# Prompt attention: VectorE's maximum of a big unit behind the next turn's copy of transposes

### What does this kernel compute?

```python
def _attn_block(q_lat, q_pe, q_pos, ckv, kpe, k_pos):
    s = (jnp.einsum('bqhl,bkl->bhqk', q_lat, ckv) + jnp.einsum('bqhr,bkr->bhqk', q_pe, kpe))
    mask = (k_pos[None, :] <= q_pos[:, None])[None, None]
    s = jnp.where(mask, s * MLA_SCALE, NEG_INF)
    p = jax.nn.softmax(s, axis=-1).astype(ckv.dtype)
    return jnp.einsum('bhqk,bkl->bqhl', p, ckv)
```

### Which lines change?

In turn `u`, VectorE took the maximum of unit `u + 3` at the end of every turn. Now an odd turn takes none, and an even turn takes two: that of the big unit `u + 2`, after the copy of transposes and, each fourth turn, the multiplication of outputs, and before the reciprocals; and then that of the small unit `u + 3`, as before. The big unit's maximum is so moved from before the odd turn's drain and the next even turn's copy to behind them. The other engines' lists are unchanged.

```diff
                         copies(u)
                     if u and u % 4 == 0:
                         output(u // 4 - 1)
+                    if u >= 2 and u % 2 == 0 and u + 2 < NU:
+                        maxima(u + 2)
                     if u % 4 == 2:
                         reciprocals(u // 4)
-                    if u + 3 < NU:
+                    if u % 2 == 0 and u + 3 < NU:
                         maxima(u + 3)
                     if v in step_at and p + 1 < PAIRS and STEPS[step_at[v]] == "D":
                         drain(p + 1, step_at[v])
```

### Where does the old version spend its time?

How to read it: one execution, slowest core, us unless ns; L and a number is a source line. 1 busy time by engine, 2 the same in 40 slices (tenths; PEclk the granted TensorE clock), 3 DMA queues, 4 the chain that set the end, 5 groups by cost and what they waited for, 6 DMA issues and landing times. The chain is left out here.

```text
span 3203.5 us, 51156 instructions
## 1 busy us (share of the span) xinstructions
PE 3000.2 (94%) x21190; PEld 2656.4 (83%) x21190; DVE 1744.6 (54%) x2823; ACT 943.1 (29%) x1554; POOL 246.8 (8%) x282
## 2 busy tenths in 40 slices
PE   6988898998999999999979889989899999999998
PEld 5975465668999999999979655666599999999998
DVE  4847566553454545544567656655535455445454
ACT  4124454552311111111231335545423111111113
POOL 3000002530000000000030000034200000000000
PEclk8987899998999999999989869999999999999999
DMA  4121102762111111111031220047421212111211
GB/s 105 40 45 39 38 5 79 250 203 69 34 53 41 46 54 46 55 40 40 23 49 41 42 60 11 25 154 230 145 61 34 60 41 60 41 41 40 60 30 70
DMA packets 226583, 207.96 MB, mean 65 GB/s; under 512 B 50260, under 2 KB 195796, under 8 KB 226148
## 3 DMA queue, kind: packets, MB, share of 16 engines
q1 hardware_dynamic: 200744, 119.38, 13.7%
q0 software_dynamic: 25600, 85.11, 8.6%
HBM read 193.58 MB, written 11.05 MB: 64 GB/s over the span
## 5 line engine op out<-in xcount | busy, mean ns | idle before, releaser
L189 PE MATMUL ps<-streamH,upH 128*128 128x344 f32 x2112 | 449.0, 321 | 6.5 <-issue 5.2
L189 PE MATMUL ps<-streamH,upL 128*128 128x344 f32 x2112 | 447.3, 320 | 0.0
L189 PE MATMUL ps<-streamL,upH 128*128 128x344 f32 x2112 | 445.9, 319 | 0.0
L2334 ACT ACTIVATE upH<-hc 128x1024 fp32r<-128x1024 f32 x88 | 93.3, 1061 | 967.8 <-PE ps L189 967.8
L189 PEld LDWEIGHTS ps<-streamH,upH 128*128 128x128 f32 x2112 | 354.5, 188 | 8.8 <-issue 6.6
L189 PEld LDWEIGHTS ps<-streamH,upL 128*128 128x128 f32 x2112 | 356.0, 188 | 0.0
L189 PEld LDWEIGHTS ps<-streamL,upH 128*128 128x128 f32 x2112 | 352.7, 188 | 0.0
L2498 DVE TENSOR_TENSOR xT<-xT,ps 128x1032 f32<-128x1032 f32 x176 | 216.0, 1228 | 227.5 <-PE ps L189 227.5
L458 PE MATMUL ps<-inH,inW 128*128 128x344 f32 (+1 forms) x1248 | 239.6, 328 | 37.7 <-DVE inW L544 37.7
L2459 DVE TENSOR_TENSOR hc<-ps,rstd 128x1032 f32<-128x1032 f32 x44 | 54.2, 1233 | 370.2 <-PE ps L189 370.2
L458 PEld LDWEIGHTS ps<-inH,inW 128*128 128x128 f32 (+1 forms) x1248 | 202.4, 186 | 47.3 <-DVE inW L544 39.2
(11 more groups left out here) (482 smaller groups left out, 4701.1 us busy)
## 6 DMA issues: line engine op xcount, KB each, us to landing
hc<-in_w_ffn_in SPq DMA_DIRECT2D x88, 512.0 KB, 4.0
hc<-in_w_ffn_out SPq DMA_DIRECT2D x44, 512.0 KB, 3.7
big<-in_w_in SPq DMA_DIRECT2D x22, 512.0 KB, 3.9
stream_raw<-in_w_out SPq DMA_DIRECT2D x16, 512.0 KB, 4.0
big<-in_x_prompt SPq DMA_DIRECT2D x2, 2048.0 KB, 10.0
out_y_prompt<-big SPq DMA_DIRECT2D x8, 512.0 KB
scratch_y<-hc SPq DMA_DIRECT2D x16, 136.0 KB, 3.2
scratch_u<-wring SPq DMA_DIRECT2D x4, 516.0 KB, 3.1
```

The costliest lines, as they stand in the source:

```text
L189: last = pe.matmul(self.ps[:, bank + n, 0:NCOL], w, x[:, n * NCOL:(n + 1) * NCOL], start=(k == 0 and i == 0), stop=(k == len(terms) - 1 an ...
L2334: act.activation(upH[u][:, :, :], raw[u], ACT.Copy).then_inc(g_wh[u], 1)
```

### What were the times without the change?

| what | value |
|---|---|
| time, median of 3 runs | 3202.15 us (3199.1 to 3204.58) |
| profiled execution, its own time | 3205.19 us |
| its span | 3203.5 us |
| TensorE matmul busy | 3000.2 us (94%) |
| VectorE busy | 1744.6 us (54%) |
| ScalarE busy | 943.1 us (29%) |
| VectorE's copies of transposes (line 1704) | 64, median 692 ns |
| VectorE's reductions to a maximum (line 1687) | 128, 291 to 1225 ns |

### What did the forecast say?

It took TensorE as the busy engine in the prompt attention, fed by VectorE; +29 + 6 - 14 = +21 us, taken as 18, gave 3220 us, 8 times in 10 between 3203 and 3234.

### Did it help?

New time over old: 1.0094, so slower.

The kernel became slower: 3232.5 us (median of 4 runs, 3228.2 to 3236.9) against 3203.0 us (3199.1 to 3204.6), a ratio of 1.0094 with a 95% interval of 1.0075 to 1.0113. That is 29.5 us more. The profiled execution has a span of 3227.7 us.

A forecast was written before the change was run, and what follows sets the result against it.

The forecast's parts named there:

- The chain: Prompt attention, even turns: VectorE's copy, then maximum, ScalarE's exponential, its drain, then TensorE, which loses some 0.9 us.
- The loss in the first three pairs of heads: Six even turns in each of three pairs lose 0.8 us on average: 14.4 us a layer, 29 in two.
- The single turn that was worked out: Turn with two blocks after it: ScalarE's drain ends near 422.6, TensorE came at 421.80, loses some 0.9 us.
- VectorE's own drains behind the maximum: Even turns of three pairs: VectorE's drains also stand behind the maximum, counted within the 0.8 us average per turn.
- The copy's gain: TensorE's wait for the copy of transposes is saved: 7.1 us a layer, 14 us in two layers.
- the last pair: Pair without drains: three turns have the next exponential late by about 1 us, 6 us in two layers.
- the discount from 21 to 18 us: Whole kernel: the sum of +21 us taken as 18, as some stalls may overlap waits already there.
- The strongest way to the other side: Drains and exponential have unseen slack, losses vanish, all 14 us gained: 3188 us; faster by over 0.2% had 0.12.
- The rival: Even turns: VectorE's copy, two maxima, reciprocals and a drain in a row make reciprocals and drains late; no chance given.

### Why was the prediction right in its direction and short in its size?

The main cause of the 29.5 us is that the exponential of each big unit starts later. ScalarE needs the unit's maximum for it. Before, VectorE took that maximum while it would have waited for TensorE's transposes anyway; after, it waits for the transposes, copies them, and takes the maximum only then. In the first layer's loop the exponentials' wait for a maximum went from 3.4 to 43.2 us. With the exponential made free of the maximum (which leaves out the softmax of big units), the same VectorE order cost 6.5 us in place of 29.5 (3207.2 against 3200.6 us, the same edit in both kernels); and the kernel before with the exponential alone made to start later, VectorE's order untouched, took 3226.7 us, 25.6 us more.

The prediction said slower, 3220 us with a range of 3203 to 3234; the time was 3232.5 us. Turns are counted from the start of each pair of heads, 0 to 15; a quarter is the four turns up to a product with the values.

- The chain was read rightly: copy, maximum, exponential, ScalarE's drain, TensorE. For a turn with the reciprocals it gave 2.8 us from the transposes to the exponential; the trace after shows 2.69. VectorE could indeed not start the copy earlier there, since it waits for TensorE.
- The loss in the first three pairs of heads was sized well, with some luck. It was put at 14.4 us a layer, as six turns in each pair by 0.8 us. Taken between products with the values, the stretches of the first layer that grew did so by 14.1 us in all, 1.7 us of it by a fall of TensorE's clock that was not in the sum, so 12.4 us without it. The single turn that was worked out was put too high: 0.9 us were expected (its own numbers, 422.6 less 421.80, give 0.8), TensorE's wait at the product was 0.40 us, and the stretch to the next big unit's transposes grew by 0.62. The six turns made up for it because more than half of their loss had the other cause that the prediction named beside the chain, VectorE's own drains behind the maximum: from big unit to big unit they grew by 11.7 us a layer, in turns 0, 2, 4, 6, 8 and 10, and 6.3 us of these, in turns 0, 6 and 8, stay when the exponential is freed from the maximum. (They are 17 turns a layer and not 18, as the change leaves the very first turn alone.)
- The copy's gain was sized right in these pairs and wrong in the last. TensorE's wait for the copy of transposes was to be saved, 7.1 us a layer. In each of the first three pairs the last quarter, whose big turn before the product has no drain, shrank by 1.4 us, 4.3 us a layer; 2.8 us were so left to the last pair.
- The term that was mis-sized most is the last pair. It was to lose "about 1 us" in three turns and get the rest of the copy's gain, so nearly nothing in the sum. It lost in four turns, by 1.30, 1.17, 1.03 and 1.76 us from one big unit's transposes to the next, and 0.6 us ahead of the first of them; the turns between them got back only 0.7 us in all, in part because ScalarE's other copies of transposes come behind the late exponential in its list and TensorE's products with the values waited for those (2.7 us from 365 to 575 us, 0.3 before). Net 5.1 us a layer, 10 in two layers. With the change left out of the last pair the kernel took 3222.7 us, 9.8 us less, and 4.5 of the 5.1 us were back in its trace.
- The fall of the clock, 1.7 us a layer in the traced execution, was in no term, and the discount from 21 to 18 us, for stalls that might overlap waits that are there already, was the wrong way. Sum as it was found, per layer: 12.4 + 5.1 + 1.7 - 4.3 = 14.9 us.
- The strongest way to the other side, slack that hides the losses and leaves 14 us of gain, came only in some turns. In the last pair the exponentials had next to none (1.54 us late, 1.30 us lost in its first turn). In the first three pairs turn 6 had it: with the exponential alone made late it began 3.62 us after the transposes where it had been 1.41, and the turn took 7.13 us as before. There VectorE's late drain made the loss in its place.

The rival, that VectorE's row of copy, maxima, reciprocals and drain is itself too long, holds for the smaller part, but for more than the 6.5 us: its 6.3 us a layer are offset by the copy's gain when the exponential is freed. TensorE's wait for VectorE's drain before a product rose from 1.3 to 4.6 us a layer, and it stays at 4.5 us then. The change in the turns with the reciprocals alone took 3207.8 us (6.3 us more), in every fourth turn alone 3216.0 us (14.6 us more). The two don't add up to 29.5 us, mostly because each half alone had part of the copy's gain that the whole had only once, and because in neither of their traces did the clock fall in the third pair.

The Trainium skill ("Perfetto Trace Analysis", section "Optimization Strategy") advises to find the gaps of the engine that binds and make what it waits for start sooner. The trace agrees with half of it: the wait for the copy, the largest one in front of TensorE's transposes, fell from 7.1 to 2.6 us; but the wait for the exponential in front of the same transposes rose from 0.3 to 4.6 us. The Trainium skill ("PSUM — Partial Sum Buffer", section "Engine vs sequencer instructions") has the queues of ScalarE and VectorE as strict first in, first out. The trace agrees in the turn that was worked out: the exponential came 1.06 us later after the transposes (2.69 against 1.63), and ScalarE's drain behind it 1.03 us later (3.69 against 2.66).

### What carries over to other kernels?

An engine that waits for its next input has room in front of that wait, and work that fits there costs nothing, as the 1.42 us of the maximum before; moved behind the wait, the same work stands on the path of whoever needs its result. Before a wait of the bound engine is removed by reordering a helper, look up who waits for the item that is pushed back, and follow it one whole round: here 4.5 us a layer of one wait were exchanged for some 10 us of others. Size each stretch with different work by itself: the pair without drains, taken as nearly even, was a third of the loss. And one turn does not stand for its neighbours: of six turns that lost about as much, three lost it to ScalarE and three to VectorE.

### What did the runs show of the hardware that was not expected?

TensorE's granted clock fell to about its half, from the level of 2.4 to that of 1.2 GHz, for some 3 us in the third pair of heads in each layer of the kernel after (0.50 from 488 to 490 us); in the loop of the kernel before it stayed at 1.00. Windows of the kernel after in that pair, first layer: stretch, length, busy time of PE, PEld, DVE, ACT, POOL with their instructions, granted clock, DMA share, GB/s.

```profile
485.50:487.40 1.90, 0.39 (x2) 0.00 (x0) 1.75 (x5) 1.53 (x5) 0.00 (x0) 1.00 0.00 0
487.40:491.50 4.10, 4.09 (x38) 3.77 (x38) 0.00 (x0) 0.00 (x0) 0.00 (x0) 0.58 0.01 4
```

TensorE had waited 1.52 us for VectorE's drain before it. The product with the values then took so much longer that the stretch from that product to the next was 14.45 us, against 12.79 us in the two pairs before, 1.7 us lost. The same wait of 1.52 us stands in those two pairs as well, and there the clock did not fall:

```profile
434.00:435.90 1.90, 0.38 (x2) 0.00 (x1) 1.74 (x5) 1.53 (x5) 0.00 (x0) 1.00 0.00 0
435.90:438.40 2.50, 2.50 (x39) 2.16 (x39) 0.00 (x0) 0.00 (x0) 0.00 (x0) 1.00 0.00 0
```

With the exponential freed from the maximum, the fall came in the second pair; with the change in three pairs alone, it came in the first pair of the first layer and in no pair of the second; with the exponential alone late, in the third pair of the first layer and the second of the second, and at both loops' ends. With the change in the turns with the reciprocals alone the three waits of 1.5 us were there and the clock stayed at 1.00. The Trainium skill ("TensorE: Matmul & The Clock Gate", section "What's actually happening") says that the clock goes by how busy TensorE has been recently. The traces agree in that each of these falls followed a wait of TensorE of 1.5 us or more; in which of several equal stretches the clock falls they leave open. New waits on the bound engine can so cost more than their own length, here 3.3 of the 29.7 us by which the two loops grew in the traced execution.
